# Trunk inputs as one stage, and a reworked layer-2 mixer, in a three-layer hybrid block on one core

### What does this kernel compute?

```python
for l in range(2):                                   # trunk
    z = split_columns(norm_and_modulate(x) @ w_in[l])
    y = attention(z), pool_branch(z), gla_branch(z)  # pool and linear attention inputs: the first part of the change
    x = x + gate * rmsnorm(sum(sigmoid(z.merge_b) * (y_b @ w_branch_b)) @ w_out[l], post_g)
# layer 2, the "mixer"
h = rms_norm(x, norm_mix_pre)
p_rwkv, u_s5, gates = split(h @ w_in_2)
p = token_shift(p_rwkv, mu)                          # p + (previous - p) * mu
r, k, v, wd, ad, gd = split(p)
w = -softplus(-(w0 + tanh(wd) @ w2)) - 0.5
a = sigmoid(a0 + ad @ a2); g = sigmoid(gd) @ g2
kk = k * k_k; kk = kk / max(norm(kk), 1e-12)         # per head of 64
k = k * (1 + (a - 1) * k_a)
y = wkv7_scan(r, exp(-exp(w)), k, v, -kk, kk * a)
y = (head_norm(y) + sum(r * k * r_k) * v) * g
s5 = state_scan(u_s5, a_bar, b_bar, c) + d * u_s5    # complex diagonal states
s5 = gelu(s5); s5 = s5 * sigmoid(s5 @ w_glu + b_glu)
x = x + rms_norm((sig(gates_r) * (y @ w_r) + sig(gates_s) * (s5 @ w_s)) @ w_out_2, norm_mix_post)
```

### Which lines change?

The four trunk input stages of each layer become one: one list of tiles, then the values on banks 1 to 4 and the pool products on banks 5 to 7, each with semaphores of its own; the S5 angle steps take other places among VectorE's tiles. The norm ahead of the mixer becomes part of the mixer's stage; its input products (`u_products`) run block by block behind the norm, with their blocks reordered. The S5 state inputs (`bu_products`) use banks 0 to 3 in four rounds, each followed by a projection on banks 4 to 7, and each round's banks are emptied by ScalarE and VectorE half and half. Keys are scaled and squared on ScalarE; the inverse root is exp(-0.5 ln(max(sum, 1e-24))) on ScalarE instead of a root on ScalarE and a reciprocal on VectorE; the decay's constant factor moves into the scale of the exponentials; `r_k` moves into the weights of the bonus sum. Twelve of the 16 gate products stay ahead of the sequence over chunks and four are put into it in parts. The orders of the three streams are changed to match. Left out below: the reordered weight plan, the banks, renamed semaphores, `out_of_frame` in halves, and the functions' unchanged lines.

```diff
+    s5 = tiles_of("w_in_2", 0, D, S5_AT, 512)
+    add("s5_in", [s5[KD * m + k] for k in range(KD) for m in range(4)], split=True)
...
-    add("s5_glu", tiles_of("s5_w_glu_2", 0, 512, 0, 512))
+        if i == 13:
+            add("s5_glu", tiles_of("s5_w_glu_2", 0, 512, 0, 512))
...
-            projection(f"pool_in{l}", tiles, first=clear_pads,
-                       aside={("scalar", 0): s5_steps, ("vector", 0): s5_angles, ("scalar", 1): s5_polar, ("vector", 1): s5_factors,
-                              ("vector", 4): s5_turns(0, 1), ("vector", 6): s5_turns(1, 2)} if last else {})
...
             tiles.append(Tile(chain(b0 + 32, h, TOK), None, copied_dve(ga, TOK)))
             for m in range(4):
                 tiles.append(Tile(chain(b0 + 40 + 8 * m, hq, TQ), copied(y_gla[:, m, :], TQ, ACT.Silu)))
-            projection(f"gla_in{l}", tiles, then=windows,
-                       aside={("vector", 1): s5_turns(2, 3), ("vector", 3): s5_turns(3, 4)} if last else {})
-
-
-            v_filled = sem(f"gla_v_filled{l}")
-
-            def v_tensor(pe):
+            last = l == DEPTH - 1
+            by_act, by_dve = projection(f"inputs{l}", tiles, first=clear_pads, then=windows,
+                                        aside={("scalar", 0): s5_steps, ("vector", 0): s5_angles, ("scalar", 1): s5_polar,
+                                               ("vector", 1): s5_factors, ("vector", 3): s5_turns(0, 2), ("vector", 9): s5_turns(2, 3),
+                                               ("vector", 10): s5_turns(3, 4), ("vector", 11): s5_turns(4, 5)} if last else {})
+            inputs = stages.pop()
+            (windowed, wd0), (v_filled, vf0) = shared("windowed", 4), shared("tile_filled", 4)
+            (mix_filled, mf0), (mix_taken, mt0) = shared("tile_filled", 4), shared("tile_dve_took", 4)
+
+            def inputs_tensor(pe):
+                inputs.tensor(pe)
                 b0 = plan[f"gla_v{l}"]
+                pe.wait_ge(*by_dve)
                 for k in range(KD):
                     for tt in range(4):
                         w = blocks.lhs(pe, b0 + 4 * k, (0, P), 4)
-                        blocks.product(pe, ps[:, tt, :], h_split[:, k, tt * P:(tt + 1) * P], w, k == 0, k == KD - 1,
+                        blocks.product(pe, ps[:, 1 + tt, :], h_split[:, k, tt * P:(tt + 1) * P], w, k == 0, k == KD - 1,
                                        v_filled if k == KD - 1 else None)
                 blocks.mark("gla_v", l)
-
-            def v_vector(dve):
-                if l == DEPTH - 1:
-                    s5_turns(4, 7)(dve)
-                for tt in range(0, 4, 2):
-                    dve.wait_ge(v_filled, tt + 1)
-                    dve.tensor_copy(gv[:, tt, :], ps[:, tt, :])
-
-            def v_scalar(act):
+                pe.wait_ge(*by_act)
+                for g in range(4):
+                    pe.wait_ge(windowed, wd0 + g + 1)
+                    if g == 3:
+                        pe.wait_ge(mix_taken, mt0 + 1)
+                    blocks.product(pe, ps[:, 5 + g % 3, 0:TQ], blocks.lhs(pe, plan[f"pool_w{l}"] + g),
+                                   pooled[:, g, :, :].rearrange("p s t -> p (s t)"), True, True, mix_filled)
+
+            def inputs_scalar(act):
+                inputs.scalar(act)
                 rounding.before(act, "gla_v", l)
-                for tt in range(1, 4, 2):
-                    act.wait_ge(v_filled, tt + 1)
-                    act.activation(gv[:, tt, :], ps[:, tt, :], ACT.Copy)
-            stages.append(Stage(v_tensor, v_scalar, v_vector, None))
-
-
-            tiles = []
-            for g in range(4):
-                tiles.append(Tile(chain(plan[f"pool_w{l}"] + g, [pooled[:, g, :, :].rearrange("p s t -> p (s t)")], TQ), None,
-                                  lambda dve, b, g=g: dve.scalar_tensor_tensor(
-                                      y_pool[:, g, :], b[:, 0:TQ], vec(f"pool_scale{l}")[:, g:g + 1], y_pool[:, g, :],
-                                      ALU.mult, ALU.mult)))
-            projection(f"pool_w{l}", tiles)
-
+                for tt in (1, 3):
+                    act.wait_ge(v_filled, vf0 + tt + 1)
+                    act.activation(gv[:, tt, :], ps[:, 1 + tt, :], ACT.Copy)
+
+            def inputs_vector(dve):
+                inputs.vector(dve)
+                if last:
+                    s5_turns(5, 7)(dve)
+                for tt in (0, 2):
+                    dve.wait_ge(v_filled, vf0 + tt + 1)
+                    dve.tensor_copy(gv[:, tt, :], ps[:, 1 + tt, :])
+                dve.wait_ge(*by_act)
+                for g in range(4):
+                    dve.wait_ge(mix_filled, mf0 + g + 1)
+                    dve.scalar_tensor_tensor(y_pool[:, g, :], ps[:, 5 + g % 3, 0:TQ], vec(f"pool_scale{l}")[:, g:g + 1], y_pool[:, g, :],
+                                             ALU.mult, ALU.mult).then_inc(mix_taken, 1)
+            stages.append(Stage(inputs_tensor, inputs_scalar, inputs_vector, None))
 
             merged, merged_split = gla_and_merge(l, TQ, (y_mla, y_pool, y_gla), gq_at, (gq, gk, gv), ga, free_at)
...
                                     [(t0, n, lambda m, c=c: posts[l][:, m, c:c + 1]) for t0, n, c in spans if t0 < TQ], at,
                                     aside={("scalar", i): s5_tables(i) for i in range(KD)} if last else {})
             if last:
-                stages.append(norm(TQ, xT[:, :, 0:TQ], h2, h2_split, scaled_by(vec("mix_pre")), 0, add=(o, inverse_o))[0])
-                return None
+                return norm(TQ, xT[:, :, 0:TQ], h2, h2_split, scaled_by(vec("mix_pre")), 0, add=(o, inverse_o))
             return norm(TQ, xT, hT, h_split, modulated_by(l + 1, spans), at + 2 * KD * TQ + 2 * TQ, add=(o, inverse_o))
 
...
-                        blocks.product(pe, ps[:, 4 + m, 0:T], blocks.lhs(pe, plan["s5_in"] + KD * m + k), hk[k], k == 0, k == KD - 1,
+                for k in range(KD):
+                    pe.wait_ge(h_ready[0], h_ready[1] + k + 1)
+                    for m in range(4):
...
+            def bu_products(pe, q):
+                pe.wait_ge(u_taken, q + 1)
+                if q:
+                    pe.wait_ge(bu_act, 2 * q)
...
+                dve.tensor_scalar(rest_of_ka, vec("k_a"), -1.0, 1.0, ALU.mult, ALU.add).then_inc(mu_done, 1)
+                for m in range(4):
+                    dve.tensor_scalar(head_rk[:, m, :], const("head_ones"), vec("r_k")[:, m:m + 1], None, ALU.mult)
...
-            def keys_vector(dve):
-                dve.wait_ge(rw_dve, 6)
-                dve.tensor_tensor(kk, k_t, wide(vec("k_k"), T), ALU.mult).then_inc(kk_ready, 1)
+                    act.activation(g_t[:, m, :], ps[:, 4 + (14 + m) % 4, 0:T], ACT.Copy).then_inc(gg_act, 1)
+
+
+            def keys_scalar(act):
+                act.wait_ge(rw_dve, 6)
+                for m in range(4):
+                    act.activation(tmp[:, m, :], k_t[:, m, :], ACT.Square, scale=vec("k_k")[:, m:m + 1]).then_inc(kk_squared, 1)
+                for m in range(4):
+                    act.activation(kk[:, m, :], k_t[:, m, :], ACT.Copy, scale=vec("k_k")[:, m:m + 1]).then_inc(kk_ready, 1)
...
             def decays_vector(dve):
-                step = steps["dve"]
                 dve.wait_ge(ww_act, 4)
-                step(dve.tensor_scalar(lw, lw, -float(np.exp(-0.5)), None, ALU.mult))
                 for m in range(4):
                     ins = dve.tensor_tensor_scan(e_t[:, m, :], const("carry")[:, 0:T], lw[:, m, :], 0.0, ALU.mult, ALU.add)
-                step(ins)
-
-            def kk_square(act):
-                act.wait_ge(kk_ready, 1)
-                act.activation(tmp, kk, ACT.Square).then_inc(kk_squared, 1)
+                steps["dve"](ins)
...
+            def kk_guard(dve):
+                dve.wait_ge(kk_sum, 4)
+                dve.tensor_scalar(flat(bonus), ps[:, 0:2, :].rearrange("p a t -> p (a t)"), 1e-24, None, ALU.max).then_inc(kk_guarded, 1)
 
             def kk_scalar(act):
-                act.wait_ge(kk_sum, 1)
-                act.activation(flat(bonus), ps[:, 0:2, :].rearrange("p a t -> p (a t)"), ACT.Sqrt).then_inc(kk_root, 1)
-
-            def kk_vector(dve):
+                act.wait_ge(kk_sum, 4)
+                for m in range(4):
+                    act.activation(tmp[:, m, :], a_t[:, m, :], ACT.Identity, bias=rest_of_ka[:, m:m + 1],
+                                   scale=vec("k_a")[:, m:m + 1]).then_inc(ka_done, 1)
+                act.wait_ge(kk_guarded, 1)
+                steps["act"](act.activation(flat(bonus), flat(bonus), ACT.Ln))
+                act.activation(flat(bonus), flat(bonus), ACT.Exp, scale=-0.5).then_inc(kk_root, 1)
+
+            def k_scaled(dve):
+                dve.wait_ge(ka_done, 4)
+                dve.wait_ge(kk_ready, 4)
+                steps["dve"](dve.tensor_tensor(k_t, tmp, k_t, ALU.mult))
+
+            def kk_scaled(dve):
                 step = steps["dve"]
                 dve.wait_ge(kk_root, 1)
```

(212 more changed lines are left out.)

52 lines of the change are left out of this document (26 added, 26 removed).

### What does the profiler show before the change?

The page is one execution under the profiler, slowest core; times in us unless marked ns, Lnnn a source line. Parts: engine busy times, 40 slices in busy tenths (PEclk is TensorE's granted clock), DMA queues, the critical chain, the costliest instruction groups (busy, mean ns, idle before and its releaser), DMA issues.

```text
span 1636.1 us, 24551 instructions
## 1 busy us (share of the span) xinstructions
PE 1392.3 (85%) x10288; PEld 1166.4 (71%) x10288; DVE 847.9 (52%) x1205; ACT 631.0 (39%) x985; POOL 717.5 (44%) x512
## 2 busy tenths in 40 slices
PE   5898899999899997878887999768499888699996
PEld 1654687677676875645776888757488777699996
DVE  0567405342423412566686458048969744488801
ACT  2454222433323223453324554635241112465542
POOL 0520144132314542320975668426563004399983
PEclk8899999999999999899998999879799998799998
DMA  8220132252434321221432435323232023266551
GB/s 341 93 65 13 41 102 91 77 180 104 167 144 178 91 90 52 77 65 29 126 103 81 129 114 168 104 65 116 77 117 80 28 78 115 66 182 185 174 181 65
DMA packets 48381, 178.16 MB, mean 109 GB/s; under 512 B 5392, under 2 KB 6416, under 8 KB 47888
## 3 DMA queue, kind: packets, MB, share of 16 engines
q1 hardware_dynamic: 48128, 174.51, 33.2%
q10 hardware_dynamic: 144, 2.10, 0.3%
HBM read 175.54 MB, written 1.05 MB: 108 GB/s over the span
## 4 chain that ended last, share of the span: by engine, by line
PE 60%; DVE 23%; ACT 7%; DMA 3%; issue 3%; POOL 2%; ACTq 1%; PEldq 0%; DVEq 0%; SPq 0%; PEld 0%
PE ps L365 15%; PE ps L369 15%; PE ps L366 14%; PE ps L367 14%; DMA panels<-weights 3%; ACT panels_hi L399 1%; POOL panels_r L410 1%; POOL panels_r L409 1%; DVE work L1745 1%; PE ps L865 1%; DVE work L978 1%; DVE work L1197 1%; DVE work L1152 1%; DVE small L912 1%; DMA const_sb<-constants 1%
## 5 line engine op out<-in xcount | busy, mean ns | idle before, releaser
L409 POOL TENSOR_TENSOR panels_r<-panels,panels_hi 128x512 fp32r<-128x512 f32 x254 | 370.1, 1457 | 892.6 <-ACT panels_hi L399 890.9
L366 PE MATMUL ps<-h_sb_r,panels_hi 128*128 128x256 f32 (+1 forms) x1408 | 454.8, 323 | 0.0
L399 ACT ACTIVATE panels_hi<-panels 128x1024 fp32r<-128x1024 f32 x254 | 267.3, 1057 | 407.4 <-PE ps L367 259.4
L410 POOL TENSOR_TENSOR panels_r<-panels,panels_hi 128x512 fp32r<-128x512 f32 x254 | 360.6, 1420 | 0.0
L365 PE MATMUL ps<-hi_sb_r,panels_hi 128*128 128x512 f32 (+1 forms) x784 | 279.3, 356 | 34.9 <-DVE h_sb_r L627 14.0
L366 PEld LDWEIGHTS ps<-h_sb_r,panels_hi 128*128 128x128 f32 x1408 | 277.2, 197 | 18.4 <-issue 1.2
L367 PE MATMUL ps<-hi_sb_r,panels_r 128*128 128x512 f32 (+1 forms) x784 | 272.9, 348 | 0.0
L365 PE MATMUL ps<-h_sb_r,panels_hi 128*128 128x256 f32 x624 | 184.3, 295 | 39.5 <-DVEq L2398 17.6
L365 PE MATMUL ps<-work_r,panels_hi 128*128 128x256 f32 (+1 forms) x560 | 179.2, 320 | 23.2 <-DVEq L2398 13.4
L365 PEld LDWEIGHTS ps<-hi_sb_r,panels_hi 128*128 128x128 f32 x784 | 153.5, 196 | 60.8 <-DVE h_sb_r L627 15.3
L367 PE MATMUL ps<-h_sb_r,panels_r 128*128 128x256 f32 x624 | 180.9, 290 | 0.0
(11 more groups left out here) (315 smaller groups left out, 1887.5 us busy)
## 6 DMA issues: line engine op xcount, KB each, us to landing
panels<-weights SPq DMA_DIRECT2D x323, 512.0 KB, 3.6
x_sb<-x_in SPq DMA_DIRECT2D x1, 2048.0 KB, 7.9
x_sb<-x_in ACTq DMA_DIRECT2D x1, 2048.0 KB, 10.5
const_sb<-constants SPq DMA_DIRECT2D x1, 1216.0 KB, 10.4
out<-x_sb SPq DMA_DIRECT2D x1, 1024.0 KB, 4.8
vec_sb<-vectors SPq DMA_DIRECT2D x1, 725.0 KB, 11.7
small<-c_in SPq DMA_DIRECT2D x1, 8.0 KB, 1.6
```

The lines of the kernel that those rows point to most:

```text
L366: pe.matmul(o, lhsT.hi, rhs.lo, start=False, stop=False)
L399: act.activation(panels_hi[:, m:m + PANEL * P], panels[:, n:n + PANEL * P], ACT.Copy).then_inc(panel_rounded, 1)
L409: pool.tensor_tensor(panels_r[:, at:at + half], panels[:, at:at + half], panels_hi[:, m:m + half], ALU.subtract)
L410: pool.tensor_tensor(panels_r[:, at + half:at + 2 * half], panels[:, at + half:at + 2 * half], panels_hi[:, m + half:m + 2 * half], ALU.su ...
```

### How long did it take before?

| what | value |
|---|---|
| time, median of 3 runs | 1641.39 us (1640.53 to 1644.26) |
| profiled execution, its own time | 1637.93 us |
| its span in the profile | 1636.1 us |
| mean granted TensorE clock | 0.938 of full speed |
| PE busy | 1392.3 us (85%) |
| DVE busy | 847.9 us (52%) |
| ACT busy | 631.0 us (39%) |
| POOL busy | 717.5 us (44%) |
| DMA | 178.16 MB, 109 GB/s in the mean |
| chain that ended last | PE 60%, DVE 23%, ACT 7%, DMA 3%, issue 3%, POOL 2% |

### What was predicted before the run?

Limiter taken to alternate between TensorE's products, panel supply (ScalarE, GpSimd) and VectorE's in-order chains, with waits between them to win; 16 + 2 + 8.7 + 14 + 5 - 4 = about 41 us gained, so 1600 us, between 1578 and 1622.

### Faster or slower?

New time over old: 0.9845, so faster.

The changed kernel took 1618.85 us (median), the kernel before beside it 1642.83 us: a ratio of 0.9845 (95% interval 0.9819 to 0.9870), so 1.3 to 1.8% faster.

A forecast was written before the change was run, and what follows sets the result against it.

The forecast's parts named there:

- VectorE's shorter chain: Mixer: reciprocal (6.5 us) and decay scaling (1.7 us) leave VectorE's chain, key, bonus and guard operations perhaps 6 us: 14 together.
- the late panel: Mixer: last input panel rounded at 1088.76, its product at 1092.43; rounding ahead of the copies removes these 3.7 us.
- the norm followed block by block: Mixer: input products that follow the norm block by block give about 5 us more (estimate).
- the hole ahead of the chunk products: 1187 to 1200 us, VectorE works 3.0 of 13 us; earlier exponentials close it, panel supply then limits: 5 of 10 us counted.
- Gates in the sequence: Sequence over chunks: the four gates put into it fill waits only in part, 4 us given back.
- Layer-1 inputs: Layer-1 input stages made one: TensorE goes on while VectorE trails, 13.5 us, plus some 2.5 us (estimate): 16 in the sum.
- rejoins: Stage ends in the trunk inputs, removed: some 2.5 us in layer 1 with the tail's pool products, about 2 in layer 0.
- Layer-0 inputs: Layer-0 input stages: TensorE is already covered, only the stage-end rejoins go, about 2 us.
- The strongest way to a slower end: ScalarE waits ahead of panel roundings, panels come late, gates lengthen the sequence: all gains lost, about 1650 us; slower 0.04.

### Why the prediction held in its range and missed in its terms

The forecast was 1600 us, 41 us faster; measured were 24 us, 1618.85 us, inside the range of 1578 to 1622 us by 3 us. The chances missed: 0.93 was put on faster, but a gain of 1.3 to 1.8% is under the 2% from which the word is used here, so the outcome is "same", which had 0.03. The main cause of the measured outcome: the trunk's input stages became 13.3 us shorter (10.0 and 3.3), mainly because TensorE no longer waits at their ends, and the mixer 11.3 us. The mixer's front and chunk products became 23.0 us shorter (231.95 to 208.92 us), but the four gate products (the sigmoid gates on the two branches) that were moved from there into the sequence over chunks made the stretch from the sequence on 11.7 us longer.

- **The gains up to the sequence, 27.7 us in sum: VectorE's shorter chain 14, the late panel 3.7, the norm followed block by block 5, the hole ahead of the chunk products 5.** This is the largest miss. With the four gates put back ahead of the sequence, where they stood before the change, the way from the norm to the sequence took 215.96 us: 16.0 us less than before, 11.7 short of the forecast. With a reciprocal of 6.57 us put back on VectorE that way grew by 3.7 us: the chain limits the front only in part. The hole, for which 5 of 10 us were counted, was a hole of VectorE's work: from 1187 to 1200 us, where it was read, TensorE was busy for all of the 13 us. After the change TensorE waits there instead, 6.6 us for VectorE's last rotation pass ahead of the chunk products.
- **Gates in the sequence, counted as 4 us back.** With the four gates alone put back ahead of it, the sequence and what follows shrank by 13.0 us and the way to it grew by 7.0: the move costs 5.9 us, and the kernel took 1611.16 us instead of 1617.18. The direction was right and the size 2 us off. The forecast's words, that gates fill waits only in part, hold for both places. TensorE was busy for 23.0 of 28.1 us between the sequence's first step and the head norm before, 34.5 of 38.8 after, so 11.5 us of further products had 5 us of waits to fill. One of them also waits 3.6 us for a bank that ScalarE frees only behind a gelu and two table loads. The chunk products themselves, with two gates fewer among them, take 85.4 to 88.4 us, not the 84.3 of before, at a granted clock of 0.94 to 0.98 instead of 1.00. The clock of 0.94 and the wait of 6.6 us stay with the four gates put back (ten among the chunk products), so they do not come of those four; two gates fewer stand ahead of the chunk products in both kernels, and no run tells that from the new orders.
- **Layer-1 inputs, 13.5 us of TensorE's waits and 2.5 us of rejoins.** The mechanism was right: TensorE waited 15.4 us at stage ends before and 1.2 us after. The size was 10.0 us, not 16. Of the waits 5.4 us came back as waits for weight panels, because GpSimd forms them beside VectorE's passes over the S5 angles: a half panel of 1.28 us took 5.45 us. Moving two of those passes to a later place left 6.6 us of such waits and the time as it was (1618.56 us). The Trainium skill, "SBUF — State Buffer", section "Who interferes with whom", states that a VectorE instruction with two inputs in SBUF contends with a GpSimd instruction that reads SBUF. The trace agrees: GpSimd's half that started 0.5 us behind the two-input pass of 4.80 us ended 1.1 us behind its end.
- **Layer-0 inputs, about 2 us for the rejoins that go.** It was 3.3 us, and every kernel with the new stage shows it (119.9 us against 123.2).
- **Input products behind the norm, 3.7 us for a weight panel that came late and 5 us for following the norm block by block.** The late panel is gone: behind the norm TensorE waits for no panel. The 5 us failed: with the norm as a stage of its own again the mixer took 318.77 us, with it merged 318.63. TensorE's first input product does start 5.0 us sooner behind the norm. But VectorE's factors of C (it forms the weights of the S5 outputs) stand between the norm and the first state inputs, and beside GpSimd's work on the panels they take 10 us instead of 7; the rest of the head start is used up before the sequence, at a place that no run shows.

The strongest way to a slower end, ScalarE rounding the panels late so that all gains are lost, did not come: on the way from the norm to the chunk products TensorE waits 3.4 us for panels, before 6.1. Not separated by a run are the late panel, the moved key operations and the new orders, which make up about 12 of the 16.0 us.

### What carries over to other kernels?

Work that fills waits is free only where the waits are: before such filler is moved, look at the new place (is that engine already the pace there?) and at the old one (what will the engine wait for once the filler is gone?). A merged stage is worth its waits only if the next limiter has room; here that was the panel supply in layer 1, and VectorE's work behind the norm. An operation on the chain that ended last need not be worth its own length: one of 6.57 us, put back, cost 3.7. A gap of one engine is not a gain by itself: in the one of VectorE's that was counted here TensorE was busy throughout. And before two gains are added, look whether one of them is only work that moved: 7.0 of the 23.0 us were gates that came back behind.

### What did the runs show of the hardware?

VectorE and GpSimd held each other up in both directions. VectorE's two-input operations on 128 x 16 elements took 0.17 us each at 771 to 777 us, with GpSimd idle, and 1.21 to 1.23 us each at 779 to 788 us, beside GpSimd's halves of 1.28 us: seven such steps ran at one step for each half panel. Operations on 128 x 512 elements took 0.68 us alone and 1.8 us beside it. A pass over 128 x 4096 elements took 4.80 us while GpSimd's half, started behind it, took 5.45 instead of 1.28; with the pass moved to a place where GpSimd was already at work, it took 8.87 us and the halves 1.32.

After a wait of 3.6 us TensorE ran at the lower of its two levels, 1.2 instead of 2.4 GHz: 256-column products came every 0.21 us behind the wait and every 0.12 us before it, and the granted clock over the ten us around it is 0.71.
